# A one-step diffusion backbone on one core: the modulation map's weights staged by column blocks, its output turned by matrix multiplications instead of 32x32 transposes

## The chip, the cores and the metric

The kernel runs on 1 core of one Trainium2 chip, as one program. The metric is the time of one execution in microseconds (us) on the device. Before the change it is 1574.42 us, the median of 3 runs (1573.87 to 1574.84).

## The reference

One inference step of a two-layer trunk over 128 context tokens (`prompt`) and 128 latent tokens (`sample`), width 1024. Layer 0 mixes tokens by a bidirectional gated linear recurrence (HGRN2, 8 heads), layer 1 by neighbourhood attention. Each mixer is followed by a mixture of 64 experts, of which each token uses 6, and one shared expert. Every sub-layer is modulated by a shift, a scale and a gate per channel, which come from a condition vector: `c_ctx` for the context tokens, `c` for the latent ones.

```python
def _modulation(cvec, ada_w, ada_b):
    m = jax.nn.silu(cvec) @ ada_w + ada_b          # (B, 1024) @ (1024, 6144)
    return jnp.split(m[:, None, :], 6, axis=-1)    # shift, scale, gate for mixer; the same for the experts
...
h = _rmsnorm(x, w) * (1 + scale) + shift           # then mixer or experts; x = x + gate * result
```

There are two layers, so twelve such parts of 1024 channels, each for two condition vectors. The weights `ada_w` are 2 x 1024 x 6144 numbers in float32, 50 MB. All this arithmetic is float32.

## The kernel before, in words

Activations stand transposed: channel `p*8 + k` is partition p, column block k, so a modulation part is needed as `mod[p, l, j, k, s]`, with s the condition vector. PE (TensorE) computes the part as rows, the vector as the stationary operand and weights moving, so the result comes out along columns and has to be turned.

**Staging.** SyncE issues the weights in blocks of 2 MB into five buffers (`stage`), in the order of a list: the four halves of modulation parts 0 and 1, and then, round by round, one block of the mixer's input projection `hgrn_w_in` (512 columns, `("in", ...)`) and none, one or two modulation halves (`("ada", l, j, half)`). A half before the change is 4 of the 8 k's with all 1024 columns of the part. Block n is loaded when block n-5 has been used.

**Rounds.** A list sets what each engine does in which order. Entries are the projection's block, the recurrence steps put in its middle, those after it, and the count of modulation halves:

```python
ROUNDS = [(0, [], [], 1), (1, [], [], 1), (2, [], [(0, DECAY)], 2), (3, [], [(0, 0)], 2), (4, [(0, 1)], [(0, 2)], 2),
          (5, [(0, 3)], [(0, 4)], 2), (6, [(0, 5)], [(0, 6)], 2), (7, [(0, 7)], [(1, DECAY)], 2),
          (8, [(1, 0)], [(1, 1)], 2), (9, [(1, 2)], [(1, 3)], 2),
          (None, [], [(1, 4)], 1), (None, [], [(1, 5)], 1), (None, [], [(1, 6), (1, 7)], 0)]
```

In a round PE does the first half of the projection's multiplications, the middle steps (`midway`), the second half, one modulation half (`ada`), the steps after, and the other modulation half. The rounds are called 0 to 12 below. Recurrence steps 0 to 2 of group g exchange decays between DVE (VectorE), ACT (ScalarE) and PE (`scores`); step 3 masks the scores on DVE and multiplies by values on PE (`values`, `turn_keys`); 4 to 7 normalise and store states. ACT does its part of both lists' steps first and then reads the projection (`project`).

**Modulation.** A half is 16 matrix multiplications (`ada`): for each of four k's, four with 32 stationary columns (2 of them the vectors, the rest zeros) and 256 moving columns, the four writing 32 partitions each of PSUM bank 7 (bank 6 for part 0). Row 32c+s then holds channels 256c to 256c+255 for vector s. When both halves are done DVE turns the bank by one 32x32 block transpose and adds the bias (`modulation`, lines L832 and L835; for the scales also L840). DVE does this between the middle steps and those after them, one part in each of rounds 2 to 10 and one in round 12; parts 0 and 1 come ahead of round 0, where the first norm (L543 on ACT, L824 on DVE) waits for them. PE's half waits for the previous part's transpose (`ada_turned`).

`mm` at L1242 records nearly every matrix multiplication, and each in float32 gives two MATMUL records and two LDWEIGHTS records. `copy` at L520 is ACT's copy out of PSUM; the profile's lines L586 to L591 are the exponentials of the decays, L936 to L962 DVE's part of them, L973 to L980 the masked scores, L984 the copy of the mixer's values.

Of the kernel before, what the change touches and what calls it, by code (L numbers as in the profile page):

```python
# [26 lines left out]
P = 128  # L27
# [20 lines left out]

C_ID, C_MASKF, C_MASKB, C_BEFORE, C_IOTA, C_WIN, C_WNEG, C_FLIP, C_END = np.cumsum(
    [0, 128, 128, 32, 128, PASSES * SLOTS, 128, 128, 128]).tolist()  # L50


def shape_constants():
# [6 lines left out]
    c[:, C_BEFORE:C_BEFORE + P] = i < j  # L60
    c[:, C_IOTA:C_IOTA + PASSES * SLOTS] = np.arange(PASSES * SLOTS)[None, :]
    start = np.clip(np.arange(GRID_W) - WIN_C // 2, 0, GRID_W - WIN_C)
    col = np.arange(P) % GRID_W
# [7 lines left out]
def build(nc, io):  # L71
    ctx = ExitStack()
    with ctx:
# [56 lines left out]
        class Scratch:  # L130
# [3 lines left out]
            def __call__(self, n, shape=None, dtype=None):  # L134
# [6 lines left out]
                 for at, count in ((ring_at, 3), (late_at, 2)) for n in range(count)]  # L141


        stage_ada = [cut(BLOCK_W, (K // 2, D), at=at + n * BLOCK_W)
                     for at, count in ((ring_at, 3), (late_at, 2)) for n in range(count)]

        sc = Scratch(scratch_at, SCRATCH_W)
# [34 lines left out]
        scan_keep = sc(UNITS * T)  # L182
        ada_cols = sc(2 * 2 * P, (2, K, 32))
        x_tok = cut(2 * D, (2, D), at=scratch_at)
# [25 lines left out]
        mask_b = consts[:, C_MASKB:C_MASKB + 32]  # L210
        before = consts[:, C_BEFORE:C_BEFORE + P]
        window = consts[:, C_WIN:C_WIN + P]
        window_neg = consts[:, C_WNEG:C_WNEG + P]
# [13 lines left out]
        cond_done = sem("cond_act_done")  # L227
        ada_ps, ada_turned, mod_done = sem("ada_in_psum"), sem("ada_turned"), sem("mod_done")
        sq_done, ssum, root = sem("squares"), sem("square_sums"), sem("root")
# [82 lines left out]
        def stage_source(what):  # L312
            if what[0] == "ada":
                _, l, j, half = what
                rows = io["ada_w"][l, :, j * D:(j + 1) * D].rearrange("(p k) n -> p k n", p=P)
                return rows[:, half * (K // 2):(half + 1) * (K // 2)]
            elif what[0] == "in":
                c = COL[what[2]] + what[1] * BLOCK
                src = io["hgrn_w_in"][0, :, c:c + BLOCK]
            else:  # L320
                src = io["na_w_qkv"][0, :, what[1] * BLOCK:(what[1] + 1) * BLOCK]
            return src.rearrange("(p k) n -> p k n", p=P)
# [17 lines left out]
        def ada_bank(part):  # L340
            return 7 if part else 6

# [25 lines left out]
        def _(sp):  # L368
# [5 lines left out]
            def load_stage(n):  # L374

                room = (stage_ada if stages[n][0] == "ada" else stage)[rooms[n]]
                sp.dma_start(room, stage_source(stages[n])).then_inc(stage_in[rooms[n]], 16)  # L377

# [135 lines left out]
        def _(act):  # L514
# [18 lines left out]
            def norm(n, shift):  # L533

                act.wait_ge(gains, 1 if n == 0 else 2)
                for k in range(4):
# [8 lines left out]
                    ins.then_inc(h_done[0], 1)  # L545

            act.wait_ge(s_small, SMALL)
            act.wait_ge(ready, 5)
# [7 lines left out]
            act.activation(lb, lb, ACT.Exp).then_inc(lb_exp, 1)  # L556
            norm_root(0)
            norm(0, mod[:, 0, 0])

# [76 lines left out]

            for b, middle, end, _ in ROUNDS:
                for g, item in middle + end:
                    recur(g, item)
                if b is not None:  # L640
                    project(b)

            def experts_front(m):
# [148 lines left out]
        def _(dve):  # L792
# [35 lines left out]
            def modulation(n):  # L828

                l, j = parts[n]  # L830
                dve.wait_ge(ada_ps, 2 * n + 2)
                dve.transpose(ada_cols[:, n % 2], psum[:, ada_bank(n), 0:2 * P].rearrange("p (i k) -> p k i", k=K))\  # L832
                   .then_inc(ada_turned, 1)
                dve.wait_ge(ada_turned, n + 1)
                dve.tensor_tensor(mod[:, l, j], ada_cols[:, n % 2, :, 0:2],  # L835
                                  ada_b[:, l, j].unsqueeze(2).broadcast_to((P, K, 2)), ALU.add).then_inc(mod_done, 1)
# [403 lines left out]
        def _(pe):  # L1240
# [32 lines left out]

            def staged(rooms_as=stage):
# [4 lines left out]
                return rooms_as[rooms[n]]  # L1279
# [12 lines left out]

            for n in range(4):
                ada(n)
            pe.wait_ge(s_table, 16)
# [105 lines left out]

            for b, middle, end, _, adas in ada_rounds():
# [324 lines left out]
```

## Time and profile before

| | before |
|---|---|
| median of 3 runs | 1574.42 us (1573.87 to 1574.84) |
| the profiled execution: its time, and its span | 1574.42 us, 1572.6 us |
| PE, PE weight loads, DVE, ACT, GpSimd busy | 95%, 68%, 30%, 28%, 1% |
| mean granted PE clock | 0.983 |
| DMA, mean over the span | 325 GB/s |

The kernel has four stages: a start of 40 us, the rounds with the recurrence (40 to 249 us), the experts of layer 0 (to about 860 us), then attention and the experts of layer 1. Busy times are shares of the span; an engine idle beside a busy one costs nothing by that alone. Matrix multiplications are pipelined: the ends of PE's records are modelled and overlap the next ones, so the pace of PE is read from starts, or from a group's whole length less the tail of its last record.

### The profile page before, as it was taken

Reading aid. Unit: us, or ns where it says so; the run is one execution under the profiler, and the core shown is the slowest. Engines: PE = TensorE matmul, PEld = TensorE weight load, DVE = VectorE, ACT = ScalarE, POOL = GpSimd, SP = SyncE. Lnnn points to the kernel's source line nnn. Section 1 sums busy time; section 2 is a strip of 40 time slices with the busy share of each in tenths; the row PEclk is TensorE's granted clock in tenths of the full one; section 3 lists DMA queues with packets and bytes.
Section 4 is the critical chain, followed back from the end, with each engine's and each line's share of the span. In section 5 each row is a group of like instructions: output and inputs, shape, how many; then the busy total and the mean of one; then the engine's idle time right before and its main releaser. Section 6 shows DMA issues by size and latency. Waiting matters only on the chain.

```text
span 1572.6 us, 30936 instructions
## 1 busy us (share of the span) xinstructions
PE 1500.4 (95%) x13231; PEld 1070.1 (68%) x13231; DVE 466.8 (30%) x937; ACT 441.3 (28%) x1095; POOL 21.3 (1%) x33
## 2 busy tenths in 40 slices
PE   4999999899999999999998998899999999999996
PEld 3868778576767676767666858766666666666664
DVE  2144451612222222222223134432222222222224
ACT  2114222323232323232322022412323232323233
POOL 0000000200000000000000000100000000000000
PEclk9999999899999999999998999899999999999998
DMA  9987877449999999999995404629999999999980
GB/s 343 379 333 278 323 302 294 187 181 400 389 403 399 399 399 401 400 398 401 402 396 157 161 21 167 240 109 374 400 401 388 411 389 408 400 396 402 400 325 28
DMA packets 101443, 510.55 MB, mean 325 GB/s; under 512 B 11256, under 2 KB 19600, under 8 KB 52240
## 3 DMA queue, kind: packets, MB, share of 16 engines
q1 hardware_dynamic: 96160, 506.25, 81.6%
q10 hardware_dynamic: 5232, 3.57, 0.7%
q8 instruction: 39, 0.64, 0.2%
q14 instruction: 12, 0.10, 0.0%
HBM read 506.65 MB, written 3.15 MB: 324 GB/s over the span
## 4 chain that ended last, share of the span: by engine, by line
PE 91%; DVE 3%; ACT 2%; DMA 1%; SPq 1%; issue 0%; DVEq 0%; ACTq 0%
PE psum L1242 89%; DMA arena<-in_table 1%; PE psum L1552 1%; SPq L377 1%; ACT arena L520 1%; DVE arena L810 0%; ACT arena L543 0%; ACT arena L751 0%; PE psum L1699 0%; DVE arena L812 0%; DVE arena L1138 0%; DVE arena L1134 0%; DVE arena L1075 0%; ACT L531 0%; SPq L372 0%
## 5 line engine op out<-in xcount | busy, mean ns | idle before, releaser
L1242 PE MATMUL psum<-arena 128*64 128x256 f32 (+9 forms) x12948 | 1465.0, 336 | 42.6 <-ACT arena L543 13.0
L1242 PEld LDWEIGHTS psum<-arena 128*64 128x64 f32 (+4 forms) x12948 | 1037.2, 136 | 465.7 <-issue 243.5
L520 ACT ACTIVATE arena<-psum 128x512 bf16<-128x512 f32 (+5 forms) x554 | 199.7, 388 | 419.4 <-PE psum L1242 321.1
L1134 DVE TENSOR_TENSOR arena<-psum,arena 128x512 f32<-128x512 f32 x128 | 88.0, 688 | 315.8 <-ACT arena L520 315.8
L520 ACT ACTIVATE arena<-arena 128x512 bf16<-128x512 f32 (+1 forms) x144 | 87.5, 617 | 111.5 <-DVE arena L1134 108.9
L1138 DVE TENSOR_TENSOR arena<-arena 128x512 bf16<-128x512 f32 x128 | 88.6, 692 | 98.0 <-ACT arena L520 98.0
L684 ACT ACTIVATE arena<-psum 128x256 f32<-128x256 f32 x64 | 24.6, 384 | 299.3 <-PE psum L1242 299.3
L1127 DVE SCALAR_TENSOR_TENSOR arena<-arena,psum 128x256 f32<-128x256 f32 x64 | 30.8, 481 | 261.6 <-ACT arena L684 261.6
L1117 DVE COPY arena<-psum 128x192 f32<-128x192 f32 x128 | 39.8, 352 | 95.9 <-PE psum L1242 95.9
L855 DVE SCALAR_TENSOR_TENSOR arena<-psum,arena 128x128 f32<-128x128 f32 x64 | 17.7, 343 | 62.6 <-PE psum L1242 62.5
L527 ACT ACTIVATE arena<-arena 128x512 f32<-128x512 f32 x20 | 12.3, 629 | 72.2 <-DVE arena L855 72.1
L1552 PE MATMUL psum<-arena 128*128 128x128 f32 x128 | 29.9, 316 | 2.0 <-DVE arena L1127 2.0
L503 POOL TENSOR_TENSOR arena<-arena 128x512 f32<-128x512 f32 (+1 forms) x16 | 18.1, 1161 | 1003.0 <-ACT arena L520 1003.0
L832 DVE STREAM_TRANSPOSE arena<-psum 128x256 f32<-128x256 f32 x12 | 5.4, 447 | 68.2 <-PE psum L1242 68.2
L520 ACT ACTIVATION_READ_ACCUMULATOR arena<-psum 64x1 f32 x128 | 25.1, 196 | 0.8
L568 ACT ACTIVATE arena<-psum 128x1024 f32<-128x1024 f32 x8 | 8.2, 1025 | 60.6 <-PE psum L1242 60.6
L1043 DVE TENSOR_TENSOR arena<-arena 128x192 bf16<-128x192 f32 x64 | 22.6, 353 | 0.0
L1552 PEld LDWEIGHTS psum<-arena 128*128 128x128 f32 x128 | 20.2, 208 | 2.9 <-DVE arena L1127 2.9
L543 ACT ACTIVATE arena<-arena 128x128 f32<-128x128 f32 x32 | 12.7, 480 | 16.9 <-DVEq L847 9.1
L936 DVE TENSOR_TENSOR arena<-arena 128x1024 f32<-128x1024 f32 x12 | 14.1, 1219 | 0.1
L810 DVE RECIPROCAL arena<-arena 128x256 f32<-128x256 f32 x5 | 8.8, 1754 | 14.5 <-ACT arena L531 14.5
L812 DVE TENSOR_TENSOR arena<-arena 128x512 f32<-128x512 f32 (+1 forms) x15 | 12.2, 866 | 0.2
(140 smaller groups left out, 303.1 us busy)
## 6 DMA issues: line engine op xcount, KB each, us to landing
arena<-in_moe_w_gate SPq DMA_DIRECT2D x64, 2048.0 KB, 9.7
arena<-in_moe_w_up SPq DMA_DIRECT2D x64, 2048.0 KB, 14.3
arena<-in_moe_w_down SPq DMA_DIRECT2D x64, 2048.0 KB, 11.0
arena<-in_ada_w SPq DMA_DIRECT2D x24, 2048.0 KB, 13.7
arena<-in_hgrn_w_in SPq DMA_DIRECT2D x10, 2048.0 KB, 13.0
arena<-in_na_w_qkv SPq DMA_DIRECT2D x6, 2048.0 KB, 19.2
arena<-in_hgrn_w_out SPq DMA_DIRECT2D x1, 4096.0 KB, 14.0
arena<-in_na_w_o SPq DMA_DIRECT2D x1, 4096.0 KB, 12.7
```

Source lines behind the costliest of these rows:

```text
L377: sp.dma_start(room, stage_source(stages[n])).then_inc(stage_in[rooms[n]], 16)
L503: pool.tensor_tensor(out, h_rest[:, a, ks], h_tok[:, part, a, ks], ALU.subtract)\
L520: return act.activation(out, in_, ACT.Copy, **kw)
L684: act.activation(silu[:, j], psum[:, 4, 0:F], ACT.Silu).then_inc(M.silu, 1)
L855: ins = dve.scalar_tensor_tensor(out=xT[:, k, at], in0=psum[:, k // 2, (k % 2) * NT + s * T:(k % 2) * NT + (s + 1) * T], scalar=g[:, k, s: ...
L1043: dve.tensor_tensor(hots, slots.unsqueeze(1).unsqueeze(1).broadcast_to(shape), ranks.unsqueeze(3).broadcast_to(shape), ALU.is_equal).then_ ...
L1117: ins = dve.tensor_copy(xg[:, j, 4:8, e * SPACE:e * SPACE + SLOTS], picked(1, e))
L1127: dve.scalar_tensor_tensor(out=hid[:, j], in0=silu[:, j], scalar=slot_w[:, j:j + 1], in1=psum[:, 4, F:2 * F], op0=ALU.mult, op1=ALU.mult). ...
L1134: dve.tensor_tensor(y_rest[:, at], psum[:, 6 + half, :], y[:, j, 0, at], ALU.subtract)\
L1138: ins = dve.tensor_tensor(y[:, j, 2, at], y_rest[:, at], y[:, j, 1, at], ALU.subtract)
L1242: return pe.matmul(out, lhsT, rhs, start=start, stop=stop, skip_group_check=True, **kw)
L1552: ins = pe.transpose(psum[:, 5, c * P:(c + 1) * P], hid[:, j, c::2], ident)
```

## The change

A modulation half now takes all 8 k's and 512 columns of the part. It is staged like the other blocks (`stage_ada` goes). Its 8 multiplications have 512 moving columns, and the four 32-partition groups of the bank each sum two of the eight k's, so the bank holds four partial sums for the same 512 channels. ACT copies the bank to a row buffer `mrow` after each half (`ada_rows`). When both halves are copied, PE makes eight multiplications (`ada_columns`), in which 128 columns of `mrow` with a stride of 8 are stationary and `sel` is moving, a 128x2 table with ones in rows 32g+s. These add the four partial sums and leave channels as partitions in 16 columns of PSUM bank 7. DVE adds the bias straight from PSUM; the block transpose is gone. The waits change with it: an even half waits for the previous part's `mod_done`, an odd one for the copy of the even half (`ada_row`), `ada_columns` for both copies, and DVE's addition for `sel_ps`. `ada_columns` stands at the end of `midway`, and `ada_rows` at the end of ACT's round. `consts` grows by 2 words and `ada_cols` (512 words) becomes `mrow` (1024).

```diff
+C_ID, C_SEL, C_MASKF, C_MASKB, C_BEFORE, C_IOTA, C_WIN, C_WNEG, C_FLIP, C_END = np.cumsum(
+    [0, 128, 2, 128, 32, 128, PASSES * SLOTS, 128, 128, 128]).tolist()
...
+    for g in range(4):
+        for s in range(2):
+            c[32 * g + s, C_SEL + s] = 1.0
...
             if what[0] == "ada":
                 _, l, j, half = what
-                rows = io["ada_w"][l, :, j * D:(j + 1) * D].rearrange("(p k) n -> p k n", p=P)
-                return rows[:, half * (K // 2):(half + 1) * (K // 2)]
+                src = io["ada_w"][l, :, j * D + half * BLOCK:j * D + (half + 1) * BLOCK]
...
+            def ada_rows(n):
+                act.wait_ge(ada_ps, n + 1)
+                if n % 2 == 0 and n >= 2:
+                    act.wait_ge(sel_ps, n // 2)
+                copy(mrow[:, (n % 2) * BLOCK:(n % 2 + 1) * BLOCK], psum[:, 7, :]).then_inc(ada_row, 1)
...
             norm_root(0)
+            for n in range(4):
+                ada_rows(n)
             norm(0, mod[:, 0, 0])
...
-            for b, middle, end, _ in ROUNDS:
+            for b, middle, end, _, adas in ada_rounds():
                 for g, item in middle + end:
                     recur(g, item)
                 if b is not None:
                     project(b)
+                for n in adas:
+                    ada_rows(n)
...
             def modulation(n):
                 l, j = parts[n]
-                dve.wait_ge(ada_ps, 2 * n + 2)
-                dve.transpose(ada_cols[:, n % 2], psum[:, ada_bank(n), 0:2 * P].rearrange("p (i k) -> p k i", k=K))\
-                   .then_inc(ada_turned, 1)
-                dve.wait_ge(ada_turned, n + 1)
-                dve.tensor_tensor(mod[:, l, j], ada_cols[:, n % 2, :, 0:2],
+                dve.wait_ge(sel_ps, n + 1)
+                dve.tensor_tensor(mod[:, l, j], psum[:, 7, 0:2 * K].rearrange("p (k s) -> p k s", s=2),
...
             def ada(n):
-                w = staged(stage_ada)
-                part, half = n // 2, n % 2
-                if half == 0 and part >= 2:
-                    pe.wait_ge(ada_turned, part)
-                for i in range(K // 2):
+                w = staged()
+                if n % 2:
+                    pe.wait_ge(ada_row, n)
+                elif n:
+                    pe.wait_ge(mod_done, n // 2)
+                for i in range(K // 4):
                     for c in range(4):
-                        ins = mm(psum[32 * c:32 * c + 32, ada_bank(part), 0:2 * P], cond_act[:, half * (K // 2) + i, :],
-                                 w[:, i, 2 * P * c:2 * P * (c + 1)], half == 0 and i == 0, half == 1 and i == K // 2 - 1)
+                        ins = mm(psum[32 * c:32 * c + 32, 7, :], cond_act[:, 4 * i + c, :], w[:, 4 * i + c, :],
+                                 i == 0, i == K // 4 - 1)
                 ins.then_inc(ada_ps, 1)
 
-            for n in range(4):
-                ada(n)
+            def ada_columns(n):
+                pe.wait_ge(ada_row, 2 * n + 2)
+                for k in range(K):
+                    ins = mm(psum[:, 7, 2 * k:2 * k + 2], mrow[:, k::K], sel, True, True)
+                ins.then_inc(sel_ps, 1)
+
+            for n in range(2):
+                ada(2 * n)
+                ada(2 * n + 1)
+                ada_columns(n)
...
                 def midway():
                     for g, item in middle:
                         recur(g, item)
+                    if part is not None:
+                        ada_columns(part)
```

Three places show what moves. Rows name line, operation, operands with their sizes, and the semaphores waited for. The first is PE in round 5, from the first half of its projection (`128x256`) through `values` (`128x128`, which waits for `scores_masked`), `turn_keys` and the second half to the modulation half. Before:

```order
L1242 MATMUL psum<-arena 128x256 [waits proj_unit1_read,stage_in1]
L1242 MATMUL psum<-arena 128x256 x15
L1242 MATMUL psum<-arena 128x128 [waits proj_unit1_read,states_in,qk_done,scores_masked]
L1242 MATMUL psum<-arena 128x128 x15
L1371 MATMUL psum<-arena 128x128 x4
L1242 MATMUL psum<-arena 128x256 x16
L1242 MATMUL psum<-arena 32x256 [waits ada_turned,stage_in2]
L1242 MATMUL psum<-arena 32x256 x15
```

And the same place of the changed kernel:

```order
L1246 MATMUL psum<-arena 128x256 [waits proj_unit1_read,stage_in1]
L1246 MATMUL psum<-arena 128x256 x15
L1246 MATMUL psum<-arena 128x128 [waits proj_unit1_read,states_in,qk_done,scores_masked]
L1246 MATMUL psum<-arena 128x128 x15
L1385 MATMUL psum<-arena 128x128 x4
L1246 MATMUL psum<-arena 128x2 [waits ada_rows]
L1246 MATMUL psum<-arena 128x2 x7
L1246 MATMUL psum<-arena 128x256 x16
L1246 MATMUL psum<-arena 32x512 [waits mod_done,stage_in2]
L1246 MATMUL psum<-arena 32x512 x7
```

Eight multiplications of two moving columns stand between the projection's halves; the modulation half has half as many instructions, twice as wide.

The second is ACT from round 4's reading of the projection (table load and the first L568) to the exponentials of round 5 (L590, L591), whose masked result `values` waits for. Before:

```order
L568 ACT_TABLE_LOAD
L568 ACTIVATE arena<-psum 128x1024 [waits proj_in_psum]
L590 ACT_TABLE_LOAD [waits qk_used]
L590 ACTIVATE arena<-arena 128x512 [waits dif_done]
L591 ACTIVATE arena<-arena 128x512
```

And in the changed kernel, where the same instructions are L573, L595 and L596 and the copies L516:

```order
L573 ACT_TABLE_LOAD
L573 ACTIVATE arena<-psum 128x1024 [waits proj_in_psum]
L516 ACTIVATE arena<-psum 128x512 [waits ada_cols_in_psum,ada_in_psum]
L516 ACTIVATE arena<-psum 128x512 [waits ada_in_psum]
L595 ACT_TABLE_LOAD [waits qk_used]
L595 ACTIVATE arena<-arena 128x512 [waits dif_done]
L596 ACTIVATE arena<-arena 128x512
```

Two copies, of which the second waits for the round's last modulation half on PE, now stand ahead of the exponentials and their table load.

The third is PE at the end of round 9 and in round 10, from `values` of group 1 on. Before:

```order
L1242 MATMUL psum<-arena 128x128 [waits proj_unit0_read,states_in,qk_done,scores_masked]
L1242 MATMUL psum<-arena 128x128 x15
L1371 MATMUL psum<-arena 128x128 x4
L1242 MATMUL psum<-arena 32x256 [waits stage_in0]
L1242 MATMUL psum<-arena 32x256 x15
L1242 MATMUL psum<-arena 32x256 [waits ada_turned,stage_in1]
L1242 MATMUL psum<-arena 32x256 x15
```

And in the changed kernel:

```order
L1246 MATMUL psum<-arena 128x128 [waits proj_unit0_read,states_in,qk_done,scores_masked]
L1246 MATMUL psum<-arena 128x128 x15
L1385 MATMUL psum<-arena 128x128 x4
L1246 MATMUL psum<-arena 32x512 [waits ada_rows,stage_in0]
L1246 MATMUL psum<-arena 32x512 x7
L1246 MATMUL psum<-arena 128x2 [waits ada_rows]
L1246 MATMUL psum<-arena 128x2 x7
L1246 MATMUL psum<-arena 32x512 [waits mod_done,stage_in1]
```

With no projection left to stand beside, the eight small multiplications follow the copy of the half just computed, and the next half waits for DVE behind them.

## Rows read from the trace of the kernel before

**Rows 1.** The page, part 4: the chain that ended last, by engine.
```profile
PE 91%; DVE 3%; ACT 2%; DMA 1%; SPq 1%; issue 0%; DVEq 0%; ACTq 0%
```

**Rows 2.** Windows of the rounds, PE: length, busy, granted clock, DMA share, GB/s.
```profile
140.00:160.00 20.00, 20.00 (x147) 1.00 0.69 257
...
220.00:240.00 20.00, 18.59 (x293) 1.00 0.72 281
```

**Rows 3.** Waits of PE, 39.9 to 236 us: all there is; us, times, longest.
```profile
PE psum L1242 <- DMA arena<-in_table: 4.8, 1, 4.8
```

**Rows 4.** Chain of 234 to 249 us, in order: start, us, what.
```profile
234.41 1.91 PE psum L1242 x32
...
236.35 0.46 DVE arena L832
...
237.25 1.24 DVE arena L984
...
239.62 2.00 PE psum L1242 x4
...
241.65 1.11 ACT arena L627
...
245.13 0.49 ACT arena L520
...
245.67 0.67 PE psum L1371 x4
...
246.36 0.61 ACT arena L520
...
247.01 3.02 PE psum L1242 x12
```

**Rows 5.** Timeline of PE, the expert ranks of layer 0: start, us, line, form, count.
```profile
309.11 1.33 PE L1242 MATMUL psum<-arena 128*128 128x64 f32 x10 [1.49 <-DVE arena L1080]
```

**Rows 6.** Groups by form, PE, 0 to 300 us: busy, mean ns.
```profile
L1242 PE MATMUL psum<-arena 128*32 128x32 f32 x384 | 5.0, 197 | 0.0
L1242 PE MATMUL psum<-arena 128*64 128x64 f32 x64 | 3.8, 225 | 0.0
```

**Rows 7.** Timeline of PE, two halves in a row, and rounds 4 and 5.
```profile
87.27 3.67 PE L1242 MATMUL psum<-arena 128*32 128x256 f32 x64
...
128.59 1.96 PE L1242 MATMUL psum<-arena 128*32 128x256 f32 x32
...
130.49 7.17 PE L1242 MATMUL psum<-arena 128*128 128x256 f32 x32
...
137.50 3.73 PE L1242 MATMUL psum<-arena 128*128 128x128 f32 x32
```

**Rows 8.** Timeline of ACT, rounds 4 and 5.
```profile
128.24 1.28 ACT L590 ACT_TABLE_LOAD   x1 [1.47 <-PE psum L1242]
129.53 0.64 ACT L590 ACTIVATE arena<-arena 128x512 f32<-128x512 f32 x1
```

**Rows 9.** Timeline of DVE: rounds 2, 3 and 5.
```profile
74.04 1.38 DVE L904 TENSOR_SCALAR arena<-arena 128x256 f32<-128x256 f32 x4
...
78.08 4.47 DVE L916 TENSOR_TENSOR_SCAN arena<-arena 128x1024 f32<-128x1024 f32 x2
...
91.65 2.35 DVE L936 TENSOR_TENSOR arena<-arena 128x1024 f32<-128x1024 f32 x2
...
95.98 0.69 DVE L955 TENSOR_TENSOR arena<-arena 128x512 f32<-128x512 f32 x1
...
134.72 1.71 DVE L980 TENSOR_TENSOR arena<-arena 32x256 f32<-32x256 f32 x4
...
136.95 0.18 DVE L835 TENSOR_TENSOR arena<-arena 128x16 f32<-128x16 f32 x1
```

**Rows 10.** Timeline of the start: PE, DVE, ACT.
```profile
26.63 5.39 PE L1242 MATMUL psum<-arena 128*32 128x256 f32 x96
...
33.28 1.94 PE L1242 MATMUL psum<-arena 128*32 128x256 f32 x32 [1.26 <-DMA arena<-in_ada_w]
...
29.10 2.43 DVE L812 TENSOR_TENSOR arena<-arena 128x512 f32<-128x512 f32 x3
...
36.28 3.18 ACT L543 ACTIVATE arena<-arena 128x128 f32<-128x128 f32 x8 [9.07 <-DVEq L847]
```

**Rows 11.** Windows of two projections, all engines: PE, PEld, DVE, ACT, POOL, clock, DMA, GB/s.
```profile
39.90:55.60 15.70, 15.61 (x68) 13.26 (x72) 0.00 (x0) 0.86 (x1) 0.00 (x0) 0.90 1.01 377
73.30:87.35 14.05, 14.05 (x72) 12.12 (x72) 8.99 (x14) 2.63 (x3) 0.00 (x0) 1.00 0.78 301
```

**Rows 12.** The page, part 6, DMA issues: KB each, median us to landing.
```profile
arena<-in_ada_w SPq DMA_DIRECT2D x24, 2048.0 KB, 13.7
arena<-in_hgrn_w_in SPq DMA_DIRECT2D x10, 2048.0 KB, 13.0
```

More of the change, by code:

```diff
@@ L46 @@
 BLOCK_W = K * BLOCK
-C_ID, C_MASKF, C_MASKB, C_BEFORE, C_IOTA, C_WIN, C_WNEG, C_FLIP, C_END = np.cumsum(
-    [0, 128, 128, 32, 128, PASSES * SLOTS, 128, 128, 128]).tolist()
+C_ID, C_SEL, C_MASKF, C_MASKB, C_BEFORE, C_IOTA, C_WIN, C_WNEG, C_FLIP, C_END = np.cumsum(
+    [0, 128, 2, 128, 32, 128, PASSES * SLOTS, 128, 128, 128]).tolist()
 def shape_constants():
@@ L141, in build @@
                  for at, count in ((ring_at, 3), (late_at, 2)) for n in range(count)]
-        stage_ada = [cut(BLOCK_W, (K // 2, D), at=at + n * BLOCK_W)
-                     for at, count in ((ring_at, 3), (late_at, 2)) for n in range(count)]
         sc = Scratch(scratch_at, SCRATCH_W)
@@ L182, in build @@
         scan_keep = sc(UNITS * T)
-        ada_cols = sc(2 * 2 * P, (2, K, 32))
+        mrow = sc(D, (D,))
         x_tok = cut(2 * D, (2, D), at=scratch_at)
@@ L211, in build @@
         before = consts[:, C_BEFORE:C_BEFORE + P]
+        sel = consts[:, C_SEL:C_SEL + 2]
         window = consts[:, C_WIN:C_WIN + P]
@@ L227, in build @@
         cond_done = sem("cond_act_done")
-        ada_ps, ada_turned, mod_done = sem("ada_in_psum"), sem("ada_turned"), sem("mod_done")
+        ada_ps, ada_row, sel_ps, mod_done = sem("ada_in_psum"), sem("ada_rows"), sem("ada_cols_in_psum"), sem("mod_done")
         sq_done, ssum, root = sem("squares"), sem("square_sums"), sem("root")
@@ L338, in picked @@
             return rows[:, :, e]
-        def ada_bank(part):
-            return 7 if part else 6
         def bank(n, count=1):
@@ L374, in load_stage @@
             def load_stage(n):
-                room = (stage_ada if stages[n][0] == "ada" else stage)[rooms[n]]
-                sp.dma_start(room, stage_source(stages[n])).then_inc(stage_in[rooms[n]], 16)
+                sp.dma_start(stage[rooms[n]], stage_source(stages[n])).then_inc(stage_in[rooms[n]], 16)
             def load_gate_up(m, j, expert):
@@ L1272, in _, with staged @@
             at_stage = [0]
-            def staged(rooms_as=stage):
+            def staged():
                 n = at_stage[0]
@@ L1278, in staged @@
                 pe.wait_ge(stage_in[rooms[n]], 16 * room_count[n])
-                return rooms_as[rooms[n]]
+                return stage[rooms[n]]
             def ada(n):
-                w = staged(stage_ada)
-                part, half = n // 2, n % 2
-                if half == 0 and part >= 2:
-                    pe.wait_ge(ada_turned, part)
-                for i in range(K // 2):
+                w = staged()
[4 more added lines that the diff above has]
+                for i in range(K // 4):
                     for c in range(4):
-                        ins = mm(psum[32 * c:32 * c + 32, ada_bank(part), 0:2 * P], cond_act[:, half * (K // 2) + i, :],
-                                 w[:, i, 2 * P * c:2 * P * (c + 1)], half == 0 and i == 0, half == 1 and i == K // 2 - 1)
+                        ins = mm(psum[32 * c:32 * c + 32, 7, :], cond_act[:, 4 * i + c, :], w[:, 4 * i + c, :],
+                                 i == 0, i == K // 4 - 1)
                 ins.then_inc(ada_ps, 1)
-            for n in range(4):
-                ada(n)
+            def ada_columns(n):
[7 more added lines that the diff above has]
+                ada_columns(n)
             pe.wait_ge(s_table, 16)
@@ L1400, in recur @@
                     state(g, 1)
-            for b, middle, end, _, adas in ada_rounds():
+            for b, middle, end, part, adas in ada_rounds():
                 def midway():
```

## The prediction

> **What bounds the kernel now.** I read the chain of waits first: 91% of it is PE [rows 1]. The change touches only the first 249 us, so I read windows of 20 us there. PE is busy through whole windows at the full clock while DMA is at 0.69 to 0.72 of its time [rows 2], and between 39.9 and 236 us PE waits for nothing but one DMA, the constant table, ahead of round 0 [rows 3]. So in rounds 0 to 9 PE's own records, back to back, are the time, and what is added to PE there is added to the span unless something else goes. From 236 us on the engines hand work to each other, and that chain is the time [rows 4]. The experts and layer 1 behind it start from its end and keep their instructions; I take them as shifted. The profiled execution took 1574.42 us (span 1572.6 and 1.8 around it), which is also the median, so the sum needs no correction.
>
> **The halves themselves: 0.** A half before is 32 records, 1.94 us by itself; two in a row are 64 in 3.67 us [rows 7], and of each the last record's tail, some 0.2 us, lies over the next, so 1.75 us each. Four stand side by side, one in each 32-partition group, and the time is that of the moving columns: 16 multiplications of 256. After, it is 8 of 512, the same number of columns in the same four groups. I take 0 for all 24. If the wider streams ran worse side by side, 10% would be 24 x 0.17 = +4 us.
>
> **The column step (`ada_columns`): 1.9 us each.** Its eight multiplications are 16 records, each with a load of 128 stationary float32 columns and only 2 moving ones. The trace has no such record. Nearest are the rank sums, 128 stationary and 64 moving: ten in 1.33 us, less a tail of some 0.25, so 0.112 to 0.12 us apart [rows 5]. With half the stationary columns and the same 64 moving, 64 records take 3.8 us, 0.059 each; with 32 and 32, four side by side, 0.013 each [rows 6]. Halving the stationary columns halves the pace while the moving ones stay, so the load sets it, and 2 moving columns instead of 64 save nothing: 16 x 0.112 = 1.8 us, and 0.1 for entering after a semaphore. Ends: 0.2 us (16 x 0.013) and 3.8 us (loads at half clock, twice as long). I take 1.9, from the row with the same load.
>
> In the Trainium skill, the page "TensorE: Matmul & The Clock Gate" (section "Back-to-back issue gap") has 1 to 64 moving columns cost about 25 ns from start to start. By that a step would be 16 x 0.025 = 0.4 us, an estimate, and the ten steps behind round 0 some 15 us cheaper; rows 5 go against it for 128 stationary float32 columns.
>
> Rounds 2 to 9 have one step each inside PE's unbroken stretch, so 8 x 1.9 = **+15.2**.
>
> **Two halves in a row: +0.8 twice.** In rounds 2 and 7 nothing stands between a round's two halves. Before, the second starts about 0.2 us ahead of the end of the first. Now it waits for ACT to copy the bank, 0.59 to 0.61 us (the copy of 246.36 is of the same size [rows 4]). So 0.2 + 0.6 = 0.8, **+1.6**. In the other rounds recurrence steps of 0.8 us or more stand between; they cover the copy.
>
> **Round 5: +1.9.** The exponentials that lead to `values` now stand behind the copy of round 4's last half. Before, they start at 129.53, behind their table load of 1.28 us, which began at 128.24 [rows 8]. That half ran from 128.59 to 130.55 [rows 7]; its copy ends at 131.2, the load (one is still needed, since the copy follows a sigmoid and the load stands behind the copies) at 132.5. The delay is 2.9 us. DVE's last masked piece ended at 134.72 + 1.71 = 136.43 [rows 9], so it would end at 139.4, while PE comes to `values` at 137.50 [rows 7]: 1.9 us of waiting. That PE's column step in round 4 delays both sides alike is in it. Bounds 0 to 3.
>
> **DVE's later start: 0.** DVE adds the bias only when PE has done the column step in the middle of a projection, some 7 us into the round, and what is queued behind it on DVE (the decay of rounds 2 and 7, the differences of 3, 4, 8 and 9, L984 in 5) starts later by that. ACT waits for those, then PE's end steps. PE still has half a projection (7 us [rows 7]) and a modulation half in front of them, against 5 us of such work per step (91.65 to 96.67 [rows 9]); the decay of 8.5 us (74.04 to 82.55 [rows 9]) is wanted only in the next round. I take 0 and keep up to 3 us, should one of them come late. An added bias without its transpose frees 0.45 us on DVE per part, worth nothing there.
>
> **The end, rounds 10 to 12: +4.0.** PE's half ends at 236.32; before, the transpose, the additions and then L984 follow at 237.25 [rows 4]. Now: copy 0.65, column step 1.9 with its tail 0.2, two small DVE operations of 0.18 [rows 9], so L984 at about 239.4, +2.2. In round 10 a further copy of 0.6 stands ahead of ACT's next table load, of which the present slack against the sums at 239.62 to 241.65 covers half: +0.3. Then round 12's column step follows the copy behind 245.13 and `turn_keys` (245.67): start at 246.75 instead of the state at 247.01, 1.8 us long, so +1.5. Bounds 2 to 6.
>
> **The start: +1.0.** Before, PE stands idle from 35.2 to 40.0, when the table lands [rows 3], and the norm behind the last gain takes 3.2 us on ACT [rows 10]. Now: half 0 from 26.63 [rows 10] to 28.5, copy, half 1 to 31.1, copy and step to 33.7; half 2 waits for the addition, which DVE can do only behind L812, ended at 31.53 [rows 10]: 33.9 to 35.9; half 3, whose weights are in at 33.28 [rows 10], 36.5 to 38.4; copy, step, two additions: 41.4; norm: first chunk 42.2. PE starts round 0 at 42.3 instead of 40.0, and the chunks' pace does not hold it longer. But round 0's projection ran at 0.90 of the clock, 15.7 us against 14.05 [rows 11], since PE had been idle for 4.8 us before; with an idle stretch of 1.3 us I expect that loss of 1.5 to go. 2.3 - 1.5 = 0.8, and 0.2 for chunks. Bounds 0 to +3.
>
> **Nothing for the DMAs.** The modulation weights now come in runs of 2 KB instead of 4; the projection's, 2 KB already, land in 13.0 us against 13.7 [rows 12]. The table may land a little later, but is no longer what PE waits for.
>
> **Sum:** 0 + 15.2 + 1.6 + 1.9 + 0 + 4.0 + 1.0 = +23.7 us on 1574.4, **1598 us**.
>
> **Rivals.**
> *Cheap small multiplications.* If with 2 moving columns the loads run one under the other, a step is about 0.4 to 0.9 us. Against: rows 5 and 6. Ten steps save 10 to 15: +9 to +14, about 1586.
> *The clock falls at the column steps.* In a step the array streams 32 columns in 1.8 us; a fall to 1.2 GHz after each would cost what it cost in round 0, some 1.5 us [rows 11]. Ten times gives +15, 1613. For: the clock did fall where PE did nothing for 4.8 us. Against: at rows 5, records of 64 columns at full clock, nothing fell behind them, and projections at full pace stand on both sides. The same page of the Trainium skill (section "What's actually happening") has the clock throttled after idling and freed by activity; by it all would hang on whether such a step counts as busy, which no row here shows, and its time would be this rival's.
> *Not slower: the weight stream paces the rounds.* If PE's busy records in rounds 2 to 9 hid waiting for weights, then 15.2 + 1.6 + 1.9 would disappear in it, and with the end at its low bound of 2 and the start at 0 the time is 1576.5, within 0.2% of before. It needs DMA near 1.0 throughout; it is 0.69 and 0.72 in two windows of rows 2, and PE's halves are as long in a full window as in a slack one [rows 7].
>
> **How the numbers follow.** Forecast 0.74; cheap small multiplications 0.11; falling clock 0.11; not slower 0.04, of which 0.01 for faster. A measurement of this kernel can tell about 0.2%, 3 us, from no change. So slower 0.96, the same 0.03, faster 0.01. The forecast's own range is 1593 to 1604, from the bounds of round 5, DVE, end and start; the range that leaves out 2 in 10 reaches half into both neighbours, 1588 to 1609.
>
> **What would show it.** 192 new records in ten places and the start; a step 1.8 us long with starts 0.11 apart (cheap: under 0.06); a granted clock of 1.0 from 60 to 240 us (else the second rival); PE idle for 0.8 in rounds 2 and 7, and 1.9 before `values` of group 0, released by DVE's last masked piece (L980 before); the first expert loads 24 us later; and from there on equal lengths. An expert stage that gets longer or shorter, or PE waiting for stage DMAs, would prove the sum wrong at its base.

## The result: 1641.6 us, slower by 4.3%

The changed kernel takes 1641.64 us (median of four runs, 1640.29 to 1643.96) against 1574.14 us for the kernel before in the same session: ratio 1.0434, 95% interval 1.0416 to 1.0452. It is slower, as forecast, but by 67.5 us instead of 24, and outside the range. The profiled execution took 1640.09 us, 65.7 more than the one of before.

The page of the changed kernel; the last line is from its part on DMA issues (count, KB each, us to landing):

```profile
span 1638.3 us, 30588 instructions
...
PE 1568.7 (96%) x13039; PEld 1114.1 (68%) x13039; DVE 460.8 (28%) x925; ACT 456.1 (28%) x1119; POOL 20.1 (1%) x33
...
PEclk8999898889999999999999899989999999999998
...
arena<-in_ada_w SPq DMA_DIRECT2D x24, 2048.0 KB, 13.4
```

The same line of the page of the kernel before:

```profile
PEclk9999999899999999999998999899999999999998
```

The 96% of PE's busy share looks like health, but it says only that PE was occupied. The clock line shows the change: of the first eight slices, some 320 us with the start and the rounds, four are below 9, where one was in the kernel before. The DMAs are as they were [rows 12].

Waits of PE from 39 to 290 us, which answer to [rows 3] (us in total, times, longest):

```profile
PE psum L1246 <- ACT arena L516: 2.3, 3, 0.8
PE psum L1246 <- DVE arena L984: 1.8, 1, 1.8
PE psum L1246 <- ACT arena L539: 1.6, 1, 1.6
```

The waits that the forecast named are there: 0.8 us between the halves of rounds 2 and 7, 1.8 before `values` of round 5, each counted from the modelled end of the record ahead of it. The start's last copy (0.7) and its norm (1.6) make the rest. All of it is under 6 us; the greater part of the loss is in records that PE executes without a gap. Group of the small multiplications, 60 to 260 us (seven steps: count, busy, mean ns), and windows laid over three of the steps and over the second half of the projection behind each (length, PE, PEld, DVE, ACT, POOL, clock, DMA share, GB/s):

```profile
L1246 PE MATMUL psum<-arena 128*128 128x2 f32 x112 | 27.0, 371 | 0.1
```

```profile
88.60:92.20 3.60, 3.60 (x18) 3.60 (x17) 0.00 (x0) 0.00 (x0) 0.00 (x0) 1.00 1.05 384
92.20:101.00 8.80, 8.80 (x37) 7.19 (x40) 8.53 (x13) 2.12 (x2) 0.00 (x0) 0.81 0.03 10
138.60:142.40 3.80, 3.80 (x17) 3.80 (x17) 0.00 (x0) 0.00 (x0) 0.00 (x0) 0.80 1.05 386
142.40:152.10 9.70, 9.70 (x37) 7.83 (x38) 7.35 (x8) 5.18 (x5) 0.00 (x0) 0.73 0.12 44
196.90:200.65 3.75, 3.75 (x17) 3.75 (x17) 0.27 (x1) 1.68 (x2) 0.00 (x0) 0.77 1.05 387
200.65:210.30 9.65, 9.65 (x37) 7.84 (x41) 0.17 (x1) 0.00 (x0) 0.00 (x0) 0.74 0.14 49
```

Two things are to be seen. First, 27.0 us over 112 records is 0.241 for each, not 0.112, so a step takes 3.6 to 3.8 us, twice the forecast. PEld is busy for the whole of each window: the loads set the pace. Second, behind every step the projection's second half, 7.0 to 7.1 us before, takes 8.8 to 10.1, because the granted clock is at its half level for part of it.

### The profile page after: what moved, and what is told of

It reads as the page before. It is cut to its first block, busy times and chain, and to the rows that moved or that the text cites. A ratio compares the mean times of both kernels' runs of the same rounds, so it can differ in the third digit from the quotient of the medians.

```text
span 1638.3 us, 30588 instructions
## 1 busy us (share of the span) xinstructions
PE 1568.7 (96%) x13039; PEld 1114.1 (68%) x13039; DVE 460.8 (28%) x925; ACT 456.1 (28%) x1119; POOL 20.1 (1%) x33
## 4 chain that ended last, share of the span: by engine, by line
PE 92%; DVE 4%; ACT 3%; DMA 1%; issue 1%; ACTq 0%; DVEq 0%
PE psum L1246 90%; PE psum L1568 1%; ACT arena L516 1%; DMA arena<-in_moe_router_bias 1%; DVE arena L859 1%; DVE arena L817 0%; ACT L527 0%; ACT arena L539 0%; ACTq L513 0%; DVE arena L1079 0%; ACT arena L523 0%; PE psum L1715 0%; DVE arena L819 0%; DVE arena L1142 0%; DVE arena L1138 0%
## 5 line engine op out<-in xcount | busy, mean ns | idle before, releaser
L1246 PE MATMUL psum<-arena 128*64 128x256 f32 (+9 forms) x12756 | 1533.2, 345 | 41.3 <-ACT arena L539 14.0
L1246 PEld LDWEIGHTS psum<-arena 128*64 128x64 f32 (+3 forms) x12756 | 1081.0, 141 | 488.7 <-issue 279.0
L516 ACT ACTIVATE arena<-psum 64x3 f32<-64x3 f32 (+6 forms) x578 | 214.5, 398 | 475.6 <-PE psum L1246 382.4
L516 ACT ACTIVATE arena<-arena 128x512 bf16<-128x512 f32 (+1 forms) x144 | 87.7, 618 | 111.8 <-DVE arena L1138 109.2
L1121 DVE COPY arena<-psum 128x192 f32<-128x192 f32 x128 | 39.9, 355 | 95.5 <-PE psum L1246 95.5
L859 DVE SCALAR_TENSOR_TENSOR arena<-psum,arena 128x128 f32<-128x128 f32 x64 | 17.7, 344 | 65.7 <-PE psum L1246 65.7
L1568 PE MATMUL psum<-arena 128*128 128x128 f32 x128 | 29.8, 315 | 2.0 <-DVE arena L1131 2.0
L516 ACT ACTIVATION_READ_ACCUMULATOR arena<-psum 64x1 f32 x128 | 25.1, 196 | 0.8
L573 ACT ACTIVATE arena<-psum 128x1024 f32<-128x1024 f32 x8 | 8.2, 1026 | 57.4 <-PE psum L1246 57.4
## 6 DMA issues: line engine op xcount, KB each, us to landing
arena<-in_na_w_o SPq DMA_DIRECT2D x1, 4096.0 KB, 13.8
```

Source lines behind the costliest of these rows:

```text
L516: return act.activation(out, in_, ACT.Copy, **kw)
L859: ins = dve.scalar_tensor_tensor(out=xT[:, k, at], in0=psum[:, k // 2, (k % 2) * NT + s * T:(k % 2) * NT + (s + 1) * T], scalar=g[:, k, s: ...
L1121: ins = dve.tensor_copy(xg[:, j, 4:8, e * SPACE:e * SPACE + SLOTS], picked(1, e))
L1246: return pe.matmul(out, lhsT, rhs, start=start, stop=stop, skip_group_check=True, **kw)
L1568: ins = pe.transpose(psum[:, 5, c * P:(c + 1) * P], hid[:, j, c::2], ident)
```

## Where the 66 us are

PE's start times in the two traces, stage by stage, counted from PE's first record (which stands at 6.3 us before and at 6.6 after). "Second half" is measured from its first record to the modulation half behind it.

| | forecast | measured | how it is read |
|---|---|---|---|
| eight column steps in rounds 2 to 9 | +15.2 | +29.8 | first record to the projection's next: 3.61, 3.59, 3.83, 3.72, 3.79, 3.61, 3.83, 3.83 |
| second halves of these rounds | 0 | +17.5 | 74.1 us in all; 56.6 at full clock (eight of 7.05 to 7.08) |
| halves in a row, rounds 2 and 7 | +1.6 | +2.0 | start of the first half to what follows the second: 3.59 before, 4.59 after, twice; the profile shows a wait of 0.8 in each |
| round 5, `values` | +1.9 | +2.0 | first half of the projection to `values`: 7.01 before, 9.00 after; the profile shows a wait of 1.8 |
| rest of rounds 2 to 9 | 0 | +0.4 | difference to the +51.7 from starts |
| end, last half of round 9 to the output projection | +4.0 | +9.5 | 13.8 before, 23.3 after |
| start and rounds 0, 1 | +1.0 | +8.0 | round 0 starts 7.3 later, round 2 8.0 later |
| everything behind | 0 | -3.7 | output projection to PE's last record: 1318.5 and 1314.8 |
| sum | +23.7 | +65.5 | |

The -3.7 I take for variation between executions: in the eight other traces of this study this stretch, with the same work in it, has 1315.1 to 1317.5 us, and the two compared here lie at either side of that. No run shows what makes it vary.

## The experiments

The first question was why a record takes 0.24 us. Theory: it is because the stationary columns are read from SBUF 8 words apart (`mrow[:, k::K]`). Rival: 2 moving columns are too few, whatever the layout. The second was what makes the clock fall, and what would be left without both.

### Side by side

ACT's copy puts the channels in the order in which they are loaded.

```diff
-                copy(mrow[:, (n % 2) * BLOCK:(n % 2 + 1) * BLOCK], psum[:, 7, :])
+                copy(mrow.rearrange("q (k p) -> q p k", k=K)[:, (n % 2) * (P // 2):(n % 2 + 1) * (P // 2)],
+                     psum[:, 7, :].rearrange("q (p k) -> q p k", k=K))
...
-                    ins = mm(psum[:, 7, 2 * k:2 * k + 2], mrow[:, k::K], sel, True, True)
+                    ins = mm(psum[:, 7, 2 * k:2 * k + 2], mrow[:, k * P:(k + 1) * P], sel, True, True)
```

> The changed kernel, except that ACT's copy writes the row buffer as [k, p], so that the 128 stationary columns of each of the eight small multiplications lie side by side instead of 8 words apart. Theory (stride): the 0.24 us from record to record in a column step is the load of stationary columns with a stride of 8 words. Then records come 0.11 to 0.12 us apart, a step is 1.9 us instead of 3.8, ten steps give back 19 us, and if the clock falls no more behind steps that are half as long, another 17 or so: 1604 to 1622 us. Rival (two moving columns): a float32 multiplication with so few moving columns costs 0.24 us whatever the stride. Then nothing changes: 1641 us, unless ACT's copy with strided writes gets longer.

Measured: 1607.62 us, ratio 1.0222 (1.0205 to 1.0239). The group of the small multiplications, 60 to 260 us (eight steps), and a step with the half projection behind it:

```profile
L1247 PE MATMUL psum<-arena 128*128 128x2 f32 x128 | 15.1, 249 | 0.2 <-PE psum L1386 0.2
```

```profile
105.87:107.60 1.73, 1.73 (x15) 1.49 (x15) 0.00 (x0) 0.00 (x0) 0.00 (x0) 1.00 1.04 393
107.60:114.60 7.00, 7.00 (x20) 3.16 (x19) 4.94 (x7) 2.30 (x4) 0.00 (x0) 1.00 0.77 283
```

15.1 us over 128 records is 0.118 for each, tails included. A step takes 1.7 to 1.8 us, 0.106 to 0.113 for each of its records. The same eight multiplications on the same numbers, in another order in SBUF: the stride doubles them. All eight second halves are back at 7.06 to 7.08 us. So 34 us, half of the loss, went with the order of one buffer. It did not come free. ACT's copies of the bank, in the changed kernel and then here:

```profile
L516 ACT ACTIVATE arena<-psum x2: 598/598/599, 102.9 to 105.6; 128x512 f32<-128x512 f32 x2
```

```profile
L516 ACT ACTIVATE arena<-psum x2: 1030/1038/1047, 96.1 to 99.3; 128x512 f32<-128x512 f32 x2
```

ACT pays 0.44 us more per copy for writing with the stride, and PE waits for it in rounds 2 and 7, in the start and at the end. The wait for `values` in round 5 is 2.3 us here, and the granted clock fell with it (0.53 from 151.6 to 155 us): `values` and `turn_keys` took 5.6 us instead of 4.1.

### 64 moving columns instead of 2

`sel` is widened with zeros, the stride stays, and DVE reads two of every 64 columns in PSUM.

```diff
-                    ins = mm(psum[:, 7, 2 * k:2 * k + 2], mrow[:, k::K], sel, True, True)
+                    ins = mm(psum[:, 7, 64 * k:64 * k + 64], mrow[:, k::K], consts[:, C_SEL:C_SEL + 64], True, True)
```

> The changed kernel with 64 moving columns instead of 2 in the column step (the table's other 62 are zeros), the stationary columns strided as in the change. Theory (stride): the load sets the pace, so 64 columns, 0.05 us of streaming, lie inside the 0.24 us and a step stays at 3.8 us. If the clock falls because the array streams almost nothing in a step, it should fall less often here: down to 1622 us with no falls, 1641 if it is the stretch itself that counts. Rival (small multiplications): with 64 moving columns a record should cost the 0.11 us of the rank sums of before, and the step 1.9 us: 1604 to 1622.

Measured: 1632.07 us, ratio 1.0368 (1.0350 to 1.0385). Same group, 60 to 260 us:

```profile
L1246 PE MATMUL psum<-arena 128*128 128x64 f32 x112 | 27.3, 397 | 0.1
```

Still 0.244 per record with 32 times the moving columns, so they aren't what a record waits for. Yet the kernel is some 10 us faster than the changed one. Only five of eight second halves are slow (8.7 us each; three at 7.0 to 7.1). That was a first hint, and no more, that what a step streams bears on the clock.

### One multiplication of the eight

This kernel leaves out seven eighths of the modulation's channels, so its result is not the reference's. It serves to price the steps.

```diff
-                for k in range(K):
+                for k in range(1):
```

> The changed kernel with one of the eight small multiplications of each column step (seven eighths of the modulation's channels are left out), all copies and waits kept. It prices the steps against everything else. Theory: steps are 10 x 3.3 us and the clock's falls behind them some 17 to 25 us, so 1583 to 1592 us, of which some 8 to 12 above before are the copies, the waits of rounds 2, 5, 7 and the longer end and start. Rival: the wide halves or the later DVE cost a good part: 1600 us or more.

Measured: 1585.05 us, ratio 1.0078 (1.0061 to 1.0095). All of the change but seven eighths of the column steps costs 11.5 us. The forecast had 8.5 for these terms (halves, waits, end, start), but that the sums are near each other is in part luck. In the profiled execution, 9.4 above that of before, the waits are near the forecast: 2.0 for the halves in a row and 2.0 for round 5. The steps' remainders take 3.2, and the stretch behind is 2.6 shorter. The end costs 1.9 and the start 2.6, without the whole steps that the forecast's +4.0 and +1.0 hold. In the start PE waited 3.4 us for the constant table, which the forecast had taken off PE's path. All eight second halves are at 7.05 to 7.08 us: the waits, the wide halves and DVE's later work don't bring the clock down there.

### The steps alone, in the kernel before

Eight small multiplications in the middle of rounds 2 to 9 read from the activations, strided or side by side. They wait for nothing, and the projection overwrites what they write.

```diff
+                    if part is not None and b is not None:
+                        for k in range(K):
+                            mm(psum[:, 2 * (b % 2) + 1, 2 * k:2 * k + 2], xT.rearrange("p k t -> p (k t)")[:, k:K * P:K], ident[:, 0:2], True, True)
```

In the second version the stationary operand is `[:, k * P:(k + 1) * P]`.

> The kernel before, with eight float32 multiplications of 128 strided stationary columns (stride 8 words, from xT) and 2 moving columns put in the middle of the projections of rounds 2 to 9; their results are overwritten. Nothing waits for them. If steps and falling clock are the whole of their cost: 8 x 3.75 = 30 us and 8 x 1.7 to 3.4 us of clock, 1618 to 1631 us. If PE's extra time were hidden by other waits: 1574 to 1600.

> The kernel before with eight steps of eight small float32 multiplications added in the middle of rounds 2 to 9, 128 stationary columns side by side in SBUF and 2 moving ones (their results are overwritten by the projection). The same steps with the stationary columns 8 words apart gave 1617.5 (1.0284). The stride decides: records 0.112 apart, a step of 1.8 us, too short for the clock to fall behind it, so +8 x 1.8 = +14 to +15, 1588. If steps of any length with 2 moving columns make the clock fall: some 1.5 us more each, 1600. If the place among the projection's records makes the pace and not the stride: 1617 as before.

Measured: 1617.53 us, ratio 1.0284 (1.0260 to 1.0308), and 1590.62 us, ratio 1.0108 (1.0091 to 1.0124). The step of round 2 and what follows, strided:

```profile
80.48:84.10 3.62, 3.62 (x18) 3.59 (x16) 2.65 (x2) 0.00 (x0) 0.00 (x0) 1.00 1.03 411
84.10:92.90 8.80, 8.80 (x34) 7.51 (x34) 0.00 (x0) 0.00 (x0) 0.00 (x0) 0.81 0.05 18
```

and side by side:

```profile
81.67:83.40 1.73, 1.73 (x18) 1.71 (x16) 1.73 (x2) 0.00 (x0) 0.00 (x0) 1.00 1.01 404
83.40:90.50 7.10, 7.10 (x38) 5.99 (x38) 0.58 (x1) 0.00 (x0) 0.00 (x0) 1.00 0.29 116
```

Nothing else of the change is in these kernels, and the same two costs appear. Strided, the eight steps take 29.8 us and the second halves 11.1 us more (six of eight slow), together 40.9; the profiled execution is 40.6 above that of before, the median 44.0, just under the expected 1618. Side by side the steps take 14.0, one second half is slow by 1.7, and the projection of round 0 is 1.4 longer, 17.1 together, as much as measured. The expectation of 1588 missed the last two, 3 us. Two more items cancel in both kernels: PE stands still for 1.7 to 1.9 us in the first half of round 5, for which the profile names no releaser, and the stretch behind the output projection is 2.2 to 2.9 shorter. Neither was followed up. The forecast's own working for the step (16 x 0.112) was thus right for columns side by side. The two kernels read the same activations with the same count of records, so the stride is all that differs between their steps.

### Twice the multiplications, with 2 and with 64 columns

Both start from the side-by-side version. Every small multiplication is made twice, so that a step is as long as the strided one without the stride.

```diff
-                for k in range(K):
+                for k in [*range(K), *range(K)]:
```

> The changed kernel with side-by-side stationary columns (1607.6 alone), every small multiplication made twice, so a step is 32 records and about 3.6 us, as long as the strided step of the changed kernel, without its stride. Theory A, the clock falls behind a stretch of about 3.5 us in which hardly anything is streamed, whatever makes it slow: the half-clock stretches between 45 and 315 us come back to some 45 us of half clock, and the time is near the changed kernel's, 1638 to 1643. Theory B, the clock falls for the strided loads themselves: only the added records count, 12 x 1.8 = +21 at most, 10 x 1.8 = +18 on the way that sets the end, 1626 to 1629, with some 14 us of half clock as in the single version.

> As the version with every small multiplication made twice from side-by-side columns, but with 64 moving columns instead of 2. The load sets the pace of both, so a step is again 32 records and about 3.6 us, with 32 times as many columns streamed. Theory A (what is streamed in a long step decides the clock): fewer falls than with 2 moving columns, 1626 to 1634, and less than 30 us of half clock between 45 and 315 us. Theory C (only the length of a step decides, whatever it streams): the same falls and the same time as with 2 moving columns.

Measured: 1654.34 us, ratio 1.0512 (1.0491 to 1.0532), with 2 moving columns, and 1634.52 us, ratio 1.0392 (1.0373 to 1.0412), with 64. The step of round 3 and what follows, 2 columns:

```profile
114.28:118.20 3.92, 3.92 (x34) 3.92 (x32) 0.00 (x0) 0.00 (x0) 0.00 (x0) 0.88 1.05 389
118.20:128.20 10.00, 10.00 (x21) 4.03 (x21) 4.94 (x7) 2.30 (x4) 0.00 (x0) 0.70 0.26 98
```

and 64 columns:

```profile
113.97:117.50 3.53, 3.53 (x33) 3.40 (x31) 0.00 (x0) 0.00 (x0) 0.00 (x0) 1.00 1.05 390
117.50:124.50 7.00, 7.00 (x19) 3.00 (x18) 4.94 (x7) 2.30 (x4) 0.00 (x0) 1.00 0.45 167
```

This is the cleanest pair: same records, same loads, PE occupied without a gap in both. With 2 columns the clock falls already in the step, and the half projection takes 10.0 us. With 64 it stays at its full level, here and behind all eight steps of rounds 2 to 9; with 2 it falls in or behind six of eight. That answers the second question as far as one trace of each can: the clock falls without the stride, and the length of the step alone does not bring it down; how little the array streams over the step does. Strided steps of the same length with 64 columns still had five falls of eight. They have half as many records, so half the columns streamed, and the stride as well, and no run separates the two. With the strided step of 2 columns the count is eight of eight in one kernel and six of eight in another, so a difference of one or two falls says little. That 32 times the columns make the kernel 20 us faster is the reverse of what a count of work says. The second came out half a us above its expectation of 1626 to 1634. The expectation of 1638 to 1643 for the first was too low. Its unstrided loads follow the clock, 0.21 us apart where it had fallen against 0.11, so six of its steps grew to 3.9 to 5.0 us; strided loads are 0.24 apart at either level.

All of it side by side ("slow" counts the second halves of rounds 2 to 9 over 8.5 us):

| kernel | stationary columns | moving | step, us | slow | time, us |
|---|---|---|---|---|---|
| changed | 8 words apart | 2 | 3.6 to 3.8 | 8 of 8 | 1641.6 |
| changed, `sel` widened | 8 words apart | 64 | 3.6 to 3.8 | 5 of 8 | 1632.1 |
| changed | side by side | 2 | 1.7 to 1.8 | 0 of 8 | 1607.6 |
| changed, twice | side by side | 2 | 3.5 to 5.0 | 6 of 8 | 1654.3 |
| changed, twice | side by side | 64 | 3.5 to 3.6 | 0 of 8 | 1634.5 |
| before, plus steps | 8 words apart | 2 | 3.6 to 3.8 | 6 of 8 | 1617.5 |
| before, plus steps | side by side | 2 | 1.7 to 1.8 | 1 of 8 | 1590.6 |

### The wait for the table

PE's one wait in the rounds of the kernel before [rows 3] stands ahead of work that doesn't read what it waits for.

```diff
-            pe.wait_ge(s_table, 16)
...
+                if m == 0:
+                    pe.wait_ge(s_table, 16)
                 mm(psum[:, 5, 0:E], before, mask[:, 0], True, True)
```

> The kernel before with PE's wait for the table of masks moved from ahead of round 0 to the first multiplication that reads it, the ranks of layer 0's experts. PE waited until 39.95 us for that table and had been idle for 4.8 us. Theory: round 0 then starts when its first activations are there, at about 37 to 38 us, so -2 to -3 us, and if the shorter idle stretch also spares the half clock that followed it another -1.5: 1569 to 1572, 0.998. Rival: the projection waits for activations or its weights by the same time, or DVE's copy that waits for the table is what is late: no change, 1574.

Measured, five rounds: 1572.05 us, ratio 0.9992 (0.9983 to 1.0001): no difference that can be told. Waits of PE, 30 to 45 us:

```profile
PE psum L1242 <- DMA arena<-in_ada_w: 2.9, 1, 2.9
PE psum L1242 <- ACT arena L543: 2.1, 1, 2.1
```

The table's wait of 4.8 us is gone, and most of it has come back as other waits: the modulation weights held PE for 2.9 us in this execution (1.3 before [rows 10]), and the norm behind them for 2.1. Round 0 started at 39.0 us instead of 40.0. The rival held: other things were late by nearly the same time.

## Why the prediction was wrong

**What bounds the kernel** held. PE's records in a row are the time in rounds 0 to 9, and no stage behind changed.

**The column step was mis-sized, 1.9 us instead of 3.7.** The step that failed is "I take 1.9, from the row with the same load": it measured 3.6 to 3.8 us. The load was not the same. The rank sums [rows 5] load columns side by side, `mrow[:, k::K]` is strided. The upper bound of 3.8 us held the true value, but for another reason (half clock), and it was left out of the range: 1593 to 1604 is formed from the bounds of round 5, DVE, end and start alone, and even those add up to 1606 at the top. The trace of before had the right row, and the prediction did not look for it: the output projection loads `late[:, h, k::K]`, float32, 8 words apart. Weight loads of 128 columns in the kernel before, first for the projection of round 2 (73.3 to 87.3 us), then for the output projection (248 to 288 us); behind them a window over a stretch of the latter:

```profile
L1242 PEld LDWEIGHTS psum<-arena 128*128 128x128 f32 x64 | 12.1, 190 | 2.0 <-issue 0.4
...
L1242 PEld LDWEIGHTS psum<-arena 128*128 128x128 f32 x145 | 34.5, 320 | 1.5 <-ACT arena L527 0.6
```

```profile
251.60:265.60 14.00, 14.00 (x60) 14.00 (x60) 0.00 (x0) 0.00 (x0) 0.00 (x0) 1.00 0.82 330
```

Same size, 190 ns and 320 ns. 14.00 us for 60 records of 256 moving columns is 0.233 each (0.24 from start to start); the projection's are 0.22 [rows 7]. Under 256 moving columns the slow load costs a tenth, under 2 it is everything. 16 x 0.233 = 3.7 us stood in the trace. The Trainium skill has a reason for it on the page "SBUF — State Buffer", section "Door 1: The DMA port swizzle": reads in one 16-byte line run at full rate, and each move to another line costs extra, so that four float32 words are what a stride may span for nothing. A stride of 8 words takes a new line each time, and 0.24 against 0.11 agrees. The experiments show the cost of this stride, not its mechanism, and no other stride was tried.

**The section of the Trainium skill that the prediction weighed** (page "TensorE: Matmul & The Clock Gate", section "Back-to-back issue gap", about 25 ns for up to 64 moving columns) was rightly set aside for these loads. The records are 0.106 to 0.113 apart at best, 0.24 as changed. So the first rival, cheap multiplications, is refuted too.

**The clock was a rival at 0.11, and it came true beside the mis-sized step.** Its price of 1.5 us per step was low: the slow second halves lose 1.7 to 3.0, 2.2 on average. What argued against it was "records of 64 columns at full clock, nothing fell behind them". Those are ten in 1.33 us [rows 5], a far shorter stretch; and the comparison was made for a step of 1.8 us. For that length it was nearly right (0 of 8, 1 of 8). The two misses are one in their cause: the stride doubled the steps, and only the long steps brought the clock down in most cases. Treating step price and clock as exclusive rivals, each with its own chance, left their sum out of the range. Combined, the rival's working gives 23.7 + 10 x 1.9 + 15 = +58, still 10 short of the measured 67.5, but of its size.

**The halves: 0** held. In the start they are 1.90 to 1.96 us at full clock, as before [rows 7, 10].

**Two halves in a row** (+1.6, measured 2.0) **and round 5** (+1.9, measured 2.0) held, and with them the working through ACT's queue.

**DVE's later start: 0** held; the waits shown above have no other entry for it.

**The end: +4.0 forecast, +9.5 measured.** The chain of the changed kernel there, to set beside [rows 4]:

```profile
296.27 0.61 ACT arena L516
296.88 0.04 issue
296.92 3.98 PE psum L1246 x16
...
300.93 0.18 DVE arena L839
...
301.25 3.65 PE psum L1246 x16
...
311.26 0.61 ACT arena L516
```

The links are those forecast. Each of the two steps is 1.9 longer than the 2.1 taken with its tail, and the half behind the first takes 3.65 us instead of 1.9, at half clock: 4.0 + 1.9 + 1.9 + 1.7 = 9.5.

**The start: +1.0 forecast, +8.0 measured.** The chain of the changed kernel, 23 to 46 us:

```profile
23.62 1.90 PE psum L1246 x16
...
28.92 3.98 PE psum L1246 x16
...
33.24 3.67 PE psum L1246 x16
...
37.68 3.67 PE psum L1246 x16
...
42.03 3.98 PE psum L1246 x16
```

Two steps of 3.98 and, between them, two halves at half clock, 3.67 instead of 1.9: 2 x 1.9 + 2 x 1.75 = 7.3 us over the forecast chain. The forecast that round 0's loss to the clock would go, 1.5 us, failed in itself as well. That projection took 16.2 us (15.5 before), since the clock was at its half level behind the second step. 1.0 + 7.3 + 1.5 + 0.7 is 10.5. Against that stands the first half, which began at 23.6 us where the forecast had 26.6, from PE's first record 3.3 earlier; that was luck, since the forecast has no reason for it. It leaves 7.2 of the 8.0 measured. The other 0.8 lies in small links of the chain, each 0.05 to 0.2 us longer than forecast.

## What to carry to other kernels

Price a small multiplication by its stationary load, and take the price from a row whose stationary operand has the same layout, not only the same size: the group line prints the shape but not the stride, so the code must be read beside it. An operand order that costs a tenth under wide streams (0.24 us per record against 0.22) doubles the cost of narrow ones; put the stride where it is cheaper, here into ACT's copies (0.44 us each, two for a step, against 1.9 us of PE per step). Even so placed, the changed kernel stays 2.2% slower than the one before. When a step of loads with hardly any columns grows to some microseconds between matrix multiplications at full pace, look at the granted clock behind it, and add that price to the step's, since here both came with the longer steps.

## What the runs showed of the hardware

- Records of 2 moving columns whose 128 stationary float32 columns lie 8 words apart take 0.22 to 0.24 us each (a step over its 16 records; 0.24 from start to start) at either clock level. With the columns side by side it is 0.106 to 0.113 at full and 0.214 at half clock.
- A PE that is busy without a gap can lose its clock. In or behind steps of 32 such records, 3.5 us long at full clock, the granted clock fell six times of eight at 2 moving columns per record, and not once of eight at 64.
- ACT's copy of 512 columns out of PSUM takes 0.60 us when it writes in order, and 1.03 to 1.05 when neighbouring elements are written 128 words apart.
- Whether a given step of 1.8 us brings the clock down stays open: it did once in the sixteen of rounds 2 to 9, in two kernels, and nothing in those traces sets that one apart.
